# Three edits in the RWKV part of a fused encoder step: the state sum moves to TensorE, the sample-state matmuls are ordered one pair at a time, the key shift comes behind two products

### What does this kernel compute?

```python
xs = p_rw + (prev - p_rw) * p['mu_shift']            # the token shift
r, k, v, wd, ad, gd = split_cols(xs, RW_SPLITS)
w = -softplus(-(p['w0'] + tanh(wd) @ p['w_decay_up'])) - 0.5
a = sigmoid(p['a0'] + ad @ p['w_a_up'])
...
def step(S, inp):
    r_t, d_t, k_t, v_t, kk_t, b_t = inp
    sa = einsum('bhij,bhj->bhi', S, kk_t)
    S = (S * d_t[:, :, None, :] - sa[..., None] * b_t[:, :, None, :]
         + v_t[..., None] * k_t[:, :, None, :])
    return S, einsum('bhij,bhj->bhi', S, r_t)

S_T, ys = lax.scan(step, wkv0, (r, decay, k, v, kk, b))
```

### What does the change do?

Three things are edited.

- State: the old state is no longer added on VectorE. TensorE brings it into the PSUM sum by a product with the identity (128 x 128, 256 columns), in front of the other products of the chunk, and VectorE only multiplies the sum with the decay.
- Samples: before, one call computed two of the four pairs, and its matmuls went around the row groups and column halves of the array; after, each call computes one pair, in which the product with `bt` and that with `kt` into the same place follow each other directly. The calls stand at level 1 (pair 0 ahead of the first update, pair 1 behind it), at level 2 (pair 2) and at level 3 (pair 3), and each pair has its own semaphore count.
- Shift: the shift of the key tile (n = 13, 17, 20) no longer stands inside `prep_operands`, ahead of the products `bt` and `kt`, but behind them.

```diff
             def pe_to_state(i, c):
                 t = TILE_AT[i]
+                lone(wk[:, 3, 0:4 * HD], ident, state[:].rearrange("p j d -> p (j d)"), True)
                 for j in range(4):
                     for p in range(2):
                         at_ = t * P + HD * p
-                        lone(wk[half(p), 3, j * HD:(j + 1) * HD], kt[half(c), j, at_:at_ + HD], vt[half(c), j, at_:at_ + HD], j == 0)
+                        lone(wk[half(p), 3, j * HD:(j + 1) * HD], kt[half(c), j, at_:at_ + HD], vt[half(c), j, at_:at_ + HD], False)
...
-            def pe_samples_new(first):
+            def pe_samples_new(n):
+                out, rows = wk[:, 3 - n % 2, :], slice(2 * DSEQ * n, 2 * DSEQ * (n + 1))
                 pe.wait_ge(v_eo_set, 2)
                 pe.wait_ge(u_eo_set, 2)
-                if first:
-                    pe.wait_ge(s_new_set, 2)
-                else:
+                if n >= 2:
+                    pe.wait_ge(s_new_set, n - 1)
+                elif n:
                     pe.wait_ge(turn_set, 3 + 2)
                 for j in range(4):
-                    for own in range(2):
-                        for n, p in ((first, 0), (first + 1, 1), (first, 1), (first + 1, 0)):
-                            out, rows = wk[half(p), 3 - n % 2, j * P:(j + 1) * P], slice(2 * DSEQ * n, 2 * DSEQ * (n + 1))
-                            at_ = SEQ + HD * p
-                            if own:
-                                done = mm(out, kt[rows, j, at_:at_ + HD], v_eo[rows, :, j * P + HD * p:j * P + HD * p + HD],
-                                          start=False, stop=True)
-                            else:
-                                done = mm(out, bt[rows, j, at_:at_ + HD], u_eo[rows, :, 4 * p + j, :], start=True, stop=False)
+                    for p in range(2):
+                        at_ = SEQ + HD * p
+                        mm(out[half(p), j * P:(j + 1) * P], bt[rows, j, at_:at_ + HD], u_eo[rows, :, 4 * p + j, :], start=True, stop=False)
+                        done = mm(out[half(p), j * P:(j + 1) * P], kt[rows, j, at_:at_ + HD],
+                                  v_eo[rows, :, j * P + HD * p:j * P + HD * p + HD], start=False, stop=True)
                 done.then_inc(s_new_mm, 1)
...
             for level in range(1, merges(1)):
                 for p in range(2):
                     pe_part(1, level, p)
-                if level in (1, 3):
-                    pe_samples_new(level - 1)
-                if level == 4:
+                if level < 4:
+                    pe_samples_new((0, 0, 2, 3)[level])
+                else:
                     pe.wait_ge(s_new_set, 3)
                     pe_turn(1, 2)
                 pe_update(1, level, 0)
+                if level == 1:
+                    pe_samples_new(1)
                 pe_update(1, level, 1)
...
                 do(V.scalar_tensor_tensor(r, r, v("r_k", j), kh[:], ALU.mult, ALU.mult), rkb_set)
-                if following in RW_AT:
-                    shift(following)
                 dve.wait_ge(exps_set, 3 * j + 3)
                 do(V.tensor_tensor(bt[:, j, :], aa[:], e0[:], ALU.mult))
                 do(V.tensor_tensor(kt[:, j, :], kh[:], e0[:], ALU.mult), prep_set)
...
-                if n in RW_AT and not (phase(n)[1] == 1 and phase(n)[0] >= 1):
+                if n in RW_AT:
                     shift(n)
...
                 n = 2 * TILE_AT[i] + c
                 dve.wait_ge(state_mm, n + 1)
-                do(V.tensor_tensor(state[:], wk[:, 3, 0:4 * HD].rearrange("p (j d) -> p j d", j=4), state[:], ALU.add))
-                do.settle()
-                do(V.tensor_tensor(state[:], state[:], pc[:, :, n:n + 1].to_broadcast([P, 4, HD]), ALU.mult), state_set)
+                do(V.tensor_tensor(state[:], wk[:, 3, 0:4 * HD].rearrange("p (j d) -> p j d", j=4),
+                                   pc[:, :, n:n + 1].to_broadcast([P, 4, HD]), ALU.mult), state_set)
...
             def dve_sample_states(n):
                 new = s_all[:, 2 * n:2 * n + 2]
-                dve.wait_ge(s_new_mm, n // 2 + 1)
+                dve.wait_ge(s_new_mm, n + 1)
```

More of the change, by code:

```diff
@@ L1780, in prep_rates, with prep_operands @@
                 do(V.tensor_tensor(kh[:], kh[:], kxs[:, j % 2, :], ALU.mult))
-            def prep_operands(j, following):
+            def prep_operands(j):
                 dve.wait_ge(ksq_mm, j + 1)
@@ L1828, in _ @@
                         prep_bonus(j - 2)
-                    prep_operands(j - 1, n + 1)
+                    prep_operands(j - 1)
                 topk_rounds(done_rounds, ROUNDS.get(n, 0))
```

### What does the profiler show before the change?

How to read it: one execution, slowest core, us unless ns; L and a number is a source line. 1 busy time by engine, 2 the same in 40 slices (tenths; PEclk the granted TensorE clock), 3 DMA queues, 4 the chain that set the end, 5 groups by cost and what they waited for, 6 DMA issues and landing times.

```text
span 1191.8 us, 25935 instructions
## 1 busy us (share of the span) xinstructions
PE 1137.4 (95%) x10613; PEld 1076.9 (90%) x10621; DVE 486.0 (41%) x850; ACT 305.6 (26%) x585; POOL 579.7 (49%) x767
## 2 busy tenths in 40 slices
PE   5999989999899999999999999999999999999995
PEld 3987988889888888878899999999999999999994
DVE  5254597783555367775344333222000022211113
ACT  4233343533233333333331122122000011210102
POOL 3442456561222136533246655565656565555651
PEclk8999999999999999999999999999999999999997
DMA  6334433120100222222232222222222222223222
GB/s 220 95 77 74 78 82 93 53 96 4 39 4 3 83 93 63 63 71 74 70 133 72 80 71 72 76 74 72 79 72 78 70 80 70 79 70 80 72 71 89
DMA packets 47176, 89.23 MB, mean 75 GB/s; under 512 B 6600, under 2 KB 9040, under 8 KB 46896
## 3 DMA queue, kind: packets, MB, share of 16 engines
q1 hardware_dynamic: 42656, 76.70, 21.4%
q10 hardware_dynamic: 4432, 11.22, 4.3%
HBM read 80.06 MB, written 7.83 MB: 74 GB/s over the span
## 4 chain that ended last, share of the span: by engine, by line
PE 81%; DVE 11%; issue 3%; ACT 2%; POOL 1%; DMA 0%; SPq 0%; DVEq 0%; POOLq 0%; ACTq 0%
PE acc L628 36%; PE acc L629 24%; PE wk L761 2%; PE acc L827 2%; PE acc L813 2%; PE acc L825 2%; PE wk L628 1%; DVE invs L1865 1%; PE wk L629 1%; PE wk L1111 1%; PE acc L1084 1%; PE acc L655 1%; PE wk L1095 1%; DVE score L1747 1%; DVE max L1741 1%
## 5 line engine op out<-in xcount | busy, mean ns | idle before, releaser
L555 POOL TENSOR_TENSOR w_lo<-w_raw,w_hi 128x512 fp32r<-128x512 f32 x242 | 321.9, 1330 | 20.1
L552 POOL TENSOR_TENSOR w_hi<-w_raw,ones_w 128x32 fp32r<-128x32 f32 x242 | 68.1, 282 | 436.7 <-PE acc L629 402.9
L628 PE MATMUL acc<-h_hi,w_hi 128*128 128x384 f32 x568 | 200.3, 353 | 4.0 <-DVE kxs L1765 2.2
L628 PE MATMUL acc<-h_lo,w_hi 128*128 128x384 f32 x568 | 192.6, 339 | 0.0
L628 PE MATMUL acc<-h_hi,w_lo 128*128 128x384 f32 x568 | 192.5, 339 | 0.0
L629 PE MATMUL acc<-h_hi,w_hi 128*128 128x256 f32 x568 | 159.0, 280 | 0.0
L629 PE MATMUL acc<-h_lo,w_hi 128*128 128x256 f32 x568 | 159.0, 280 | 0.0
L629 PE MATMUL acc<-h_hi,w_lo 128*128 128x256 f32 x568 | 158.9, 280 | 0.0
L553 POOL TENSOR_SCALAR w_hi<-w_raw 128x480 fp32r<-128x480 f32 x242 | 149.8, 619 | 0.0
L628 PEld LDWEIGHTS acc<-h_hi,w_hi 128*128 128x128 f32 x568 | 107.4, 189 | 11.7 <-issue 5.5
L629 PEld LDWEIGHTS acc<-h_hi,w_hi 128*128 128x128 f32 x568 | 107.4, 189 | 0.5
(11 more groups left out here) (387 smaller groups left out, 2244.1 us busy)
## 6 DMA issues: line engine op xcount, KB each, us to landing
w_raw<-w SPq DMA_DIRECT2D x242, 256.0 KB, 2.6
line_scratch<-line ACTq DMA_DIRECT2D x8, 384.0 KB
xT<-xT SPq DMA_DIRECT2D x4, 640.0 KB, 6.0
x<-xT ACTq DMA_DIRECT2D x1, 2560.0 KB, 9.6
y<-x ACTq DMA_DIRECT2D x8, 320.0 KB, 2.6
bias_p<-line_scratch SPq DMA_DIRECT2D x8, 256.0 KB, 4.3
kc<-k_cache SPq DMA_DIRECT2D x8, 256.0 KB, 2.7
vc<-v_cache SPq DMA_DIRECT2D x8, 256.0 KB, 2.7
```

The source lines that it names most:

```text
L552: nc.gpsimd.tensor_tensor(hi[:, s, 0:LEAD], w_raw[:, r, 0:LEAD], ones_w[:], ALU.mult).then_inc(w_high, 1)
L555: nc.gpsimd.tensor_tensor(lo[:, s, :], w_raw[:, r, :], hi[:, s, :].bitcast(F32), ALU.subtract).then_inc(w_split, 1)
L628: mm(out[:, 0:CUT], w_, x_[:, k0 + b, 0:CUT], start=go, stop=end)
```

### What were the times without the change?

| | |
|---|---|
| three executions | 1193.55 us median (1190.26 to 1197.25) |
| profiled execution | 1193.55 us, span 1191.8 us |
| TensorE busy (PE) | 1137.4 us, 95% |
| VectorE busy (DVE) | 486.0 us, 41% |
| ScalarE busy (ACT) | 305.6 us, 26% |
| GpSimd busy (POOL) | 579.7 us, 49% |
| chain that ended last | PE 81%, DVE 11%, issue 3%, ACT 2%, POOL 1% |

### What happened to the run time?

Change in run time: +0.69%.

The changed kernel takes 1201.56 us (median; 1196.81 to 1211.27), the kernel before 1192.81 us (1189.31 to 1197.25) beside it. The ratio is 1.0069, with a 95% interval of 1.0051 to 1.0087: slower by 0.7%. The profiled execution of the changed kernel took 1206.26 us with a span of 1204.5 us, so it is one of its slower ones; its waits and its order of work can be read, its length stands for the upper part of the range.

The account below looks back on a forecast made before the run. The prediction took TensorE to bound the kernel nearly throughout, alternating in the scan with short waits for VectorE. Samples +6.5, state +1 and shift +1 summed to +8.5 us, 1202 us, with a range of 1195.5 to 1208.5 us.

Parts of the forecast that it names:

- The three terms: Sample products +6.5 us, state sum +1 us and key shift +1 us, together +8.5 us.
- Samples: Sample products on TensorE in the scan: four pairs add 7 to 10 us, 2 us taken off for waits, +6.5 counted.
- Its price: Sample products: 110 to 120 ns per instruction at 128 columns, a pair of 32 at 2.8 to 3.4 us instead of 0.95.
- The other half of that term: Sample products: part hides in TensorE's waits for the inverses, 6.0 us in 15; 2 us taken off.
- State: State sum in the scan: VectorE loses 0.34 us, TensorE gains a 0.5 us product, each eight times; together +1 us.
- the balance: State sum: the first chunk's product fits in the state wait, gaining 0.2 us; in the second chunk TensorE loses 0.4 us.
- Shift: Key tile: rate waits of 4.5 us mostly vanish, later release adds about 2.5 us; one wait swapped for another, +1 us.

### Why was the prediction right in sum and wrong in its terms?

The prediction said 1202 us, slower by 8.5 us, with a range of 1195.5 to 1208.5 us; measured were 1201.56 us against 1192.81 us. The direction, the size and the main cause were right. The three terms were not equally good: the samples were priced too high, the state too low, and the two errors cancelled. That the time came out within 0.5 us was luck.

**Main cause.** The kernel is slower because TensorE needs longer in the scan, for the sample products in their new order and places and for the identity products of the state sum, and the waits that the edits take away are worth less: with the sample products alone edited the kernel took 1197.51 us, with the state sum alone 1195.92 us, against 1193.17 us, which is +4.3 and +3.2 us at equal mean clock (0.98 us for each 0.001 of mean granted clock, by a line through all executions). With the key shift alone it was -0.6 ± 0.8 us. Together 6.9 of the 7.4 us by which the changed kernel is slower at equal clock.

**Samples: predicted +6.5, measured +4.3 ± 0.9 us.** That neighbours on the same part of the array don't overlap and that the pace would fall was right. Its price was the step that failed. The prediction took the 62 ns that an instruction of 64 columns needs in one place, in the products of the solve, and scaled it with the columns to 110 to 120 ns. Measured is 55 ns at 128 columns and 2.4 GHz, so a pair takes 1.95 us, not 2.8 to 3.4, and the four pairs add 4 us, not 7 to 10. The reason given was off as well: with the two column halves in turn, so that no product follows one in its own place, four instructions still took 0.22 us; the rate of eight in 0.22 us came back only where a pair on other rows followed. The rows that the moving data enters are what neighbours must not share. The Trainium skill, page "TensorE: Matmul & The Clock Gate", section "Wait — 56ns, not 53.3ns?", has back-to-back matmuls at the columns over the clock, 106.7 ns for 128 columns at 1.2 GHz, and at 2.4 GHz about 2.5 ns on top, 55.6 ns; the trace agrees with 107 and 55 ns.

The other half of that term was too kind. The prediction let 2 us hide in TensorE's waits for the inverses. In the kernel with the samples alone these waits went down by 1.0 us only (6.0 to 5.0 us in total), and the spreading over the levels brought a new one: pair 2 needs the bank from which VectorE takes pair 0, so level 2 runs in series through VectorE's two operations, the pair and the update, and at full clock is 2.9 us longer, of which 1.95 are the pair. With only the order of the products edited and the calls left at levels 1 and 3 the kernel took 1195.76 us, +2.1 ± 1.1 us at equal clock. Order and spreading thus share the cost in about equal parts; the interval doesn't allow a finer split. By the profiles, at full clock, the two calls of the order alone add 3.0 us, and the levels of the kernel with the samples alone are 5.0 us longer.

**State: predicted +1, measured +3.2 ± 0.8 us.** The prediction gave 0.2 us back in the first chunk of each tile and took 0.4 us in the second, four times. With the state edit alone a tile's period went from 30.24 to 30.97 us, 0.73 us instead of 0.2. With the identity product left out as well, so that nobody adds the old state, it was 29.78 us. So VectorE's shorter work is worth 0.46 us a tile, one chunk of the two; the other chunk's hand-over isn't waited for. The identity products cost 1.19 us a tile, 0.6 each where 0.5 was predicted. The step that failed was the balance: the second product lies in full on TensorE's path, and the first doesn't fit into the wait of 0.6 to 1.1 us once VectorE is 0.4 us sooner. The end of the scan fits: from the last of the periods' masks to the first attention product, which holds the third and the fourth prompt tile, it takes 41.9 us with the edit and 40.2 us in a kernel without it (the one with the sample order alone), both at full clock, 1.7 us more. Two periods of 0.73 us and these 1.7 us make 3.2 us, the measured cost.

**Shift: predicted +1, measured -0.6 ± 0.8 us.** The mechanism was right: TensorE waited 4.5 us for the rates and 2.2 for the key tile before, and with the shift alone moved 7.0 us for the key tile and none for the rates. The longer wait replaced the two on the same tile.

**The clock.** In the profiled execution of the changed kernel TensorE ran at 1.2 GHz from about 298.5 to 315.6 us, amid the sample products, and that piece of work took 36.99 us instead of 24.98. It invites the story that the narrow products bring the clock down and that this is the slowdown. The executions say otherwise for the median: the mean granted clock is 0.9853 in the changed kernel and 0.9860 in the kernel before, worth 0.7 us. A fall of some microseconds occurs in each profiled execution of either kind, here or there in the scan or ahead of it; the one in the changed kernel's profile was long, and that execution lay 5 us above its median. What a long one costs shows in the range, up to 1211.27 us at a mean clock of 0.977. Whether the narrow products make long falls likelier stays open. The profiles hint at it for this place: between 290 and 330 us the mean granted clock was 0.74, 0.91, 0.96 and 0.83 in the four kernels with the new order of the products (all three edits, the samples alone, the order alone, the halves in turn), and 1.00, 1.00, 1.00 and 0.96 in the four with the old one, but that is one execution of each.

### What carries over to other kernels?

Small matmuls that use different row groups of the array should be neighbours in program order; taking column halves in turn doesn't do it. A sum moved from VectorE to TensorE costs an identity product on the engine that sets the end, and must be priced against the waits that are left once VectorE is sooner, not against those of the trace before: here 1.19 us a tile for the identity products against 0.46 us a tile gained. Compare two profiled executions piece by piece only where both have the same granted clock; otherwise read periods that repeat, or put the clock into the comparison.

### What did the hardware show that was not expected?

- A matmul of 128 columns on 32 rows x 64 columns of the array takes 55 ns at 2.4 GHz behind another one on the same rows, whether in the same column half or in the other; with other rows next to it, two take that time (27 ns each).
- In the same core an instruction of 64 columns in one place of 64 rows x 64 columns takes 62 ns (the products of the solve, L864, 16 in 1.00 us), more than one of 128 columns here; why was not tested.
- In the changed kernel's profile the clock fell to 1.2 GHz at about 298.5 us after TensorE had been busy for 1.69 of the 2 us from 294 us and for all of the 2 us from 296 us, and it stayed there while PE was busy for 9.70 of the 10 us from 300 us. Before the fall the engine had run the first pair of sample products, on one row group; in the kernel with the state sum alone it fell too (0.94 over 292.5 to 319.5 us), with the samples in their old order.
- The time of an execution follows its mean granted clock at 0.98 us for each 0.001, over a range from 0.977 to 0.991.
